# Attention units in another order: the prompt tile before the two sample tiles

## The chip, the cores and the metric

The kernel runs on one core of one Trainium2 chip. The metric is the time of one execution in device microseconds (us). TensorE is called PE, VectorE DVE, ScalarE ACT, GpSimd POOL and SyncE SP, as in the profile. A line such as L1695 is a line of the kernel before the change.

## The reference, cut to what matters

One step of a two-layer network runs over 128 prompt tokens and 256 sample tokens (width 1024, 16 heads of 64). The second layer mixes tokens by attention. Prompt tokens see prompt tokens alone. Sample tokens see a window of sample tokens, with a learned bias for each pair, and 128 cached context keys, all in one softmax:

```
def context_attention(q, k, v):            # prompt: 128 queries, 128 keys
    s = einsum('bhqd,bhkd->bhqk', q * dh ** -0.5, k)
    return einsum('bhqk,bhkd->bhqd', softmax(s), v)

def neighbourhood_attention(q, k, v, k_ctx, v_ctx, rpb_l):   # sample: 256 queries
    s_win = einsum('bhrqd,bhrkwd->bhrqkw', qg, kg) + bias     # 256 keys and a bias
    s_ctx = einsum('bhrqd,bhld->bhrql', qg, k_ctx)            # 128 context keys
    pr = softmax(concatenate([s_win, s_ctx]))
    return p_win @ v_win + p_ctx @ v_ctx

mix = merge_heads(o) @ w_o
```

The order in which tiles and heads are taken has no part in the result.

## The kernel before, in words

The tokens lie in three tiles of 128: tile 0 is the prompt, tiles 1 and 2 are the sample. Everything ahead of the attention (the first layer, then the products for Q, K and V) and everything behind it (the product with `w_o` at L1565, the residual, and an expert layer that takes the second half of the time) works on all three tiles.

Attention is cut into 48 **units**, one for a tile and a head, in the order of the list `units` (L433): tile 1, tile 2, tile 0, 16 heads each. Each engine walks through this list by itself, and semaphores tie them together.

- PE runs 51 rounds (L1733). Round u has `scores(u)`, then `turn_probs(u - 2)`, then `values(u - 3)`. For a sample unit `scores` is the bias multiplied by the identity (L1690, 256 columns), Q times the sample keys into the same place (L1692, 256 columns) and Q times the context keys (L1693, 128 columns); for a prompt unit it is one product of 128 columns (L1695). `turn_probs` transposes the probabilities in blocks of 128 by the helper at L1483: three blocks for a sample unit, one for a prompt unit. `values` multiplies each block with V (L1720). From u = 2 on `scores(u)` waits until the exponentials of unit u - 2 are done (`p_ok`).
- DVE takes each row's maximum (L1324) and copies the transposed probabilities out of PSUM (L1302).
- ACT takes the exponential (L935), with a table load ahead of the first.
- When 16 units of a tile are through, DVE scales the tile's output by the softmax sums (`output_scaled`: a reciprocal and two products, L1307 and L1309), PE transposes it in eight blocks (`turn_output`, L1483 again) and DVE copies it into `hn_t` (`output_in`, L1319). For the first two tiles of the list this stands among the units of the next tile: `output_scaled` in DVE's iterations 20 and 36, `turn_output` in PE's rounds 22 and 38, `output_in` in DVE's iterations 23 and 39. For the last tile it stands behind all units.
- The product with `w_o` waits for all three tiles (`o_ok`, 3).

The bias comes by 32 transfers from SP (L503). POOL adds a mask to it (L617) and signals `bias_ok`. PE waits for `bias_ok` at L1678, once, ahead of all units. The first two units wait for the copies of V out of PSUM as well (`v_dve_ok`, `v_ok`; ACT's at L924).

Of the kernel before, what the change touches and what calls it, by code (L numbers as in the profile page):

```python
# [35 lines left out]
TILES = (T_PROMPT + T_SAMPLE) // P  # L36
GRID_W = 64
HEADS, HD = 16, 64
# [72 lines left out]
def hybrid_step(nc, consts, x_prompt, x_sample, state_lru, cache_k, cache_v, c, c_ctx, norm1_g, norm2_g,  # L111
# [5 lines left out]
    with ctx:  # L117
# [3 lines left out]
        def sem(name):  # L121
            return ctx.enter_context(nc.semaphore(name))
# [180 lines left out]
        bias_ok = sem("bias_ok")  # L303
# [126 lines left out]
        PB = 6  # L430


        units = [(t, h) for t in (1, 2, 0) for h in range(HEADS)]  # L433

        def reverse(v):

# [603 lines left out]
        def _(dve):  # L1040
            n_chain = [0]

            def ordered(ins):

                n_chain[0] += 1
                ins.then_inc(chain_d, 1)
                dve.wait_ge(chain_d, n_chain[0])
# [157 lines left out]
            def split_low(j, s, count, pieces):  # L1205

                for n in pieces:
                    raw, high = split_piece(j, s, 0, n)
                    _, low = split_piece(j, s, 1, n)
                    dve.wait_ge(hi_ok, count + (n + 1))  # L1210
                    dve.tensor_tensor(low, raw, high.bitcast(F32), ALU.subtract).then_inc(lo_ok, 1)  # L1211
# [80 lines left out]
            for n in range(0, 6, 2):  # L1292
                f, t = n // 3, n % 3
                dve.wait_ge(v_ps, 6 * f + 3 + t + 1)
                dve.tensor_copy(v_tok[:, t, f * 512:(f + 1) * 512], ps[:, n, :]).then_inc(v_dve_ok, 1)
            def prob_turned(u):

                n = 384 if units[u][0] else P
                dve.wait_ge(pt_ps, u + 1)
                if u >= 2:  # L1300
                    dve.wait_ge(pv, u - 1)
                dve.tensor_copy(pt_buf[:, u % 2, 0:n], ps[:, 2 + u % 2, 0:n]).then_inc(pt_ok, 1)  # L1302

            def output_scaled(ti, tt):

                dve.wait_ge(pv, HEADS * (ti + 1))
                ordered(dve.reciprocal(sums[:, tt, :], sums[:, tt, :]))  # L1307
                for hf in range(2):
                    ins = dve.tensor_tensor(o_tok[ti % 2][:, 512 * hf:512 * hf + 512].rearrange("p (h d) -> p h d", d=HD),  # L1309
                                            ps[:, 4 + 2 * (ti % 2) + hf, :].rearrange("p (h d) -> p h d", d=HD),  # L1310
                                            sums[:, tt, 8 * hf:8 * hf + 8].unsqueeze(2).to_broadcast([P, 8, HD]),
                                            ALU.mult)
                ins.then_inc(on_ok, 1)

            def output_in(ti, tt):

                dve.wait_ge(ot_ps, ti + 1)
                src = ps[:, 4 + 2 * (ti % 2):6 + 2 * (ti % 2), :].rearrange("p a (c q) -> p (a c) q", q=P)
                dve.tensor_copy(hn_t[:, :, TOK[tt]:TOK[tt] + P], src[:, :, ::-1] if tt else src).then_inc(o_ok, 1)  # L1319

            for u, (t, h) in enumerate(units):
                n = 384 if t else P
                dve.wait_ge(sc_ps, u + 1)
                dve.tensor_reduce(nmx[:, u % 2, :], ps[:, u % 2, 0:n], AX_X, ALU.max, negate=True).then_inc(max_ok, 1)  # L1324
                if u >= 2:
                    prob_turned(u - 2)
                for ti, tt in enumerate((1, 2)):
                    if u == HEADS * (ti + 1) + 4:
                        output_scaled(ti, tt)
                    if u == HEADS * (ti + 1) + 7:  # L1330
                        output_in(ti, tt)
            prob_turned(len(units) - 2)
            prob_turned(len(units) - 1)
            output_scaled(2, 0)
            output_in(2, 0)
            dve.wait_ge(st_kv, 32)
            residual(2, lambda t, hf: 3 * hf + t)

# [2 lines left out]
            for n in range(0, 6, 2):  # L1341
                dve.wait_ge(hk_ps, n + 1)
                t, hf = n // 2, n % 2
# [137 lines left out]
        def _(pe):  # L1481
# [193 lines left out]
                        ins = turn(ps[:, 6 + k // 4, (k % 4) * P:(k % 4 + 1) * P], kc_tok[:, k * P:(k + 1) * P])  # L1675
                    ins.then_inc(ctx_t, 1)
            pe.wait_ge(ctx_ok, 1)
            pe.wait_ge(bias_ok, 1)  # L1678

            def scores(u):  # L1680
                t, h = units[u]
                r, ci = 64 * (h % 2), h // 2
                if u >= 2:
                    pe.wait_ge(p_ok, u - 1)
                else:
                    pe.wait_ge((v_dve_ok, v_ok)[u], 1)
                q = q_t[r:r + 64, ci, TOK[t]:TOK[t] + P]
                if t:
                    j0 = 6 * h + 2 - 2 * (t - 1)
                    pe.matmul(ps[:, u % 2, 0:256], ident, bias[:, j0:j0 + 4, :].rearrange("p a b -> p (a b)"),  # L1690
                              start=True, stop=False)
                    pe.matmul(ps[:, u % 2, 0:256], q, kk_t[r:r + 64, ci, S0:W], start=False, stop=True)  # L1692
                    ins = pe.matmul(ps[:, u % 2, 256:384], q, kc_t[r:r + 64, ci, :], start=True, stop=True)  # L1693
                else:
                    ins = pe.matmul(ps[:, u % 2, 0:P], q, kk_t[r:r + 64, ci, 0:P], start=True, stop=True)  # L1695
                ins.then_inc(sc_ps, 1)
# [36 lines left out]
            for u in range(n_units + 3):  # L1733
                if u < n_units:
                    scores(u)
                if 2 <= u <= n_units + 1:
                    turn_probs(u - 2)
                if u >= 3:
                    values(u - 3)
                for ti in range(2):  # L1740
                    if u == HEADS * (ti + 1) + 6:
                        turn_output(ti)
# [12 lines left out]
            for n in range(6):  # L1755
                t, hf = n // 2, n % 2
# [104 lines left out]
```

## Time and profile before

| | |
|---|---|
| time, median of three runs | 2035.98 us (2033.57 to 2038.91) |
| the profiled execution's own time | 2037.2 us |
| its span, first to last instruction | 2035.4 us |
| mean granted PE clock | 0.952 |
| PE busy | 1855.4 us (91%) |
| DVE, ACT, POOL busy | 864.5, 660.1, 95.6 us |
| share of the chain that ended last | PE 84%, DVE 8% |

Times in the profile are microseconds from the span's start. The granted clock of a stretch is the share of PE's 2.4 GHz that the chip let through: 1.00 is 2.4 GHz and 0.50 is 1.2 GHz; PE runs at one of these two levels at a time. Busy time of PE is modelled at its ends, so PE's rows are best compared by their starts. A bracket behind a row is the engine's idle time before it and what ended it. The attention stage runs from 809.2 us (the first scores) to 912.6 us (the start of the product with `w_o`).

### The profile page before, as it was taken

How to read it: one execution, taken by the hardware profiler on the slowest of the kernel's cores; microseconds unless marked ns; L12 is line 12 of the kernel's file. 1: busy time of each engine (PE TensorE's matmuls, PEld its weight loads, DVE VectorE, ACT ScalarE, POOL GpSimd, SP SyncE). 2: the span in 40 equal slices, each digit the busy share in tenths (PEclk: the TensorE clock that was granted, in tenths of full speed). 3: DMA queues.
4: the chain of work that ended last, by engine and by line, in shares of the span. 5: the costliest groups of instructions: out<-in, count | busy, mean ns of one | idle time of the engine just before them, and what ended most of it. 6: DMA issues, size and time to landing. Idle time of an engine off the chain costs nothing.

```text
span 2035.4 us, 20928 instructions
## 1 busy us (share of the span) xinstructions
PE 1855.4 (91%) x7812; PEld 1275.5 (63%) x7813; DVE 864.5 (42%) x1183; ACT 660.1 (32%) x980; POOL 95.6 (5%) x92
## 2 busy tenths in 40 slices
PE   6999899699999699998699999999999999999793
PEld 2444444488888698774566666666666666666562
DVE  0301720533332552441554656555555653233454
ACT  1103210433332422221344445454444442222332
POOL 2111110000000020000000000000000000000001
PEclk9999999799999799989599999999999999999897
DMA  9666657533323543103469999999999996436683
GB/s 293 215 207 207 207 207 275 171 124 124 124 73 135 90 138 115 31 1 124 175 221 299 371 304 366 306 352 332 330 348 313 359 311 211 160 120 215 230 277 114
DMA packets 359037, 436.50 MB, mean 214 GB/s; under 512 B 32332, under 2 KB 311528, under 8 KB 358968
## 3 DMA queue, kind: packets, MB, share of 16 engines
q1 hardware_dynamic: 334160, 397.44, 59.7%
q10 hardware_dynamic: 20456, 25.21, 3.6%
q0 software_dynamic: 4352, 12.88, 1.8%
q8 instruction: 50, 0.82, 0.2%
q14 instruction: 19, 0.16, 0.0%
HBM read 417.57 MB, written 17.93 MB: 214 GB/s over the span
## 4 chain that ended last, share of the span: by engine, by line
PE 84%; DVE 8%; issue 3%; ACT 2%; DMA 1%; ACTq 1%; DVEq 0%; POOL 0%; POOLq 0%
PE ps L1586 34%; PE ps L1603 16%; PE ps L1510 8%; PE ps L1551 5%; PE ps L1614 4%; PE ps L1565 4%; PE ps L1483 4%; PE ps L1653 3%; DVE split L1211 2%; PE ps L1668 2%; PE ps L1720 1%; PE ps L1692 1%; PE ps L1690 1%; DVE extra_split L1275 1%; PE ps L1545 1%
## 5 line engine op out<-in xcount | busy, mean ns | idle before, releaser
L1586 PE MATMUL ps<-split,hi_x 128*128 128x512 f32 (+1 forms) x2304 | 689.6, 384 | 25.9 <-issue 20.4
L1211 DVE TENSOR_TENSOR split<-ring,split 128x1024 fp32r<-128x1024 f32 (+1 forms) x432 | 468.8, 1130 | 111.8 <-ACT split L827 110.2
L1586 PEld LDWEIGHTS ps<-split,hi_x 128*128 128x128 f32 x2304 | 416.9, 191 | 110.7 <-issue 34.1
L1586 PE MATMUL ps<-split,lo_x 128*128 128x512 f32 (+1 forms) x1152 | 437.2, 380 | 0.0
L827 ACT ACTIVATE split<-ring 128x1024 fp32r<-128x1024 f32 (+1 forms) x432 | 389.3, 976 | 59.1 <-issue 39.1
L1603 PE MATMUL ps<-ring,work 128*128 128x512 f32 x792 | 357.9, 593 | 3.7 <-DVE work L1244 3.7
L855 ACT ACTIVATE work<-ps 128x256 f32<-128x256 f32 (+1 forms) x144 | 52.8, 367 | 658.4 <-PE ps L1586 658.3
L1586 PEld LDWEIGHTS ps<-split,lo_x 128*128 128x128 f32 x1152 | 219.8, 191 | 41.7
L1238 DVE TENSOR_TENSOR work<-work,ps 128x256 f32<-128x256 f32 (+1 forms) x144 | 57.3, 398 | 443.6 <-ACT work L855 443.6
L1603 PEld LDWEIGHTS ps<-ring,work 128*128 128x128 f32 x792 | 147.9, 189 | 150.6 <-issue 142.8
L1510 PE MATMUL ps<-ring,cond 128*2 128x256 f32 x576 | 129.2, 385 | 9.2 <-DMA ring<-in_w_mod_dram 9.2
L1551 PE MATMUL ps<-hn_t,ring 128*128 128x386 f32 x320 | 108.3, 499 | 9.6 <-DVE work L1189 6.7
L1510 PEld LDWEIGHTS ps<-ring,cond 128*2 128x2 f32 x576 | 49.0, 86 | 87.8 <-DMA ring<-in_w_mod_dram 9.5
L1551 PEld LDWEIGHTS ps<-hn_t,ring 128*128 128x128 f32 x320 | 61.6, 194 | 55.2 <-DVE work L1189 7.3
L1483 PEld LDWEIGHTS ps<-k_sb,work 128*128 128x128 f32 (+1 forms) x281 | 37.9, 140 | 85.3 <-issue 42.7
L1483 PE MATMUL ps<-k_sb,work 128*128 128x128 f32 (+1 forms) x281 | 55.8, 277 | 28.7 <-DVE work L1238 27.4
L1244 DVE COPY work<-ps 128x256 f32<-128x256 f32 (+1 forms) x108 | 43.4, 402 | 85.6 <-PE ps L1483 85.6
L1614 PE MATMUL ps<-extra_split,h_split 128*128 128x512 f32 x264 | 78.6, 397 | 0.7 <-DVE h_split L1256 0.7
L712 ACT ACTIVATE work<-ps 2x512 f32<-2x512 f32 x24 | 14.0, 586 | 160.5 <-PE ps L1510 132.0
L1653 PE MATMUL ps<-hi_x,ring_split 128*128 128x386 f32 x192 | 52.1, 350 | 8.2 <-DVE ring_split L1275 8.2
L1614 PEld LDWEIGHTS ps<-extra_split,h_split 128*128 128x128 f32 x264 | 49.1, 188 | 12.2 <-DVE h_split L1256 1.1
L1483 PE MATMUL ps<-k_sb,xn 128*128 128x128 f32 x120 | 21.9, 361 | 28.6 <-DVE xn L1082 26.3
(217 smaller groups left out, 1469.2 us busy)
## 6 DMA issues: line engine op xcount, KB each, us to landing
ring<-in_moe_w_gate_dram SPq DMA_DIRECT2D x80, 1024.0 KB, 8.1
ring<-in_moe_w_up_dram SPq DMA_DIRECT2D x80, 1024.0 KB, 10.6
ring<-in_moe_w_down_dram SPq DMA_DIRECT2D x80, 1024.0 KB, 5.8
ring<-in_w_mod_dram SPq DMA_DIRECT2D x36, 1024.0 KB, 6.1
mod_extra<-in_w_mod_dram SPq DMA_DIRECT2D x12, 1024.0 KB, 6.2
ring<-in_w_qkv_dram SPq DMA_DIRECT2D x6, 2048.0 KB, 8.9
ring<-in_w_in_dram SPq DMA_DIRECT2D x5, 2048.0 KB, 10.1
ring<-in_ffn_w_gate_dram SPq DMA_DIRECT2D x10, 1024.0 KB, 7.7
```

The source lines that it names most:

```text
L827: act.activation(high, raw, ACT.Copy).then_inc(hi_ok, 1)
L855: act.activation(buf[0][:, 0:WIDTH[j]], ps[:, 0, 0:WIDTH[j]], ACT.Silu).then_inc(silu_ok[k], 1)
L1211: dve.tensor_tensor(low, raw, high.bitcast(F32), ALU.subtract).then_inc(lo_ok, 1)
L1238: dve.tensor_tensor(buf[1][:, 0:w], buf[0][:, 0:w], ps[:, 0, w:2 * w], ALU.mult).then_inc(h_ok[k], 1)
L1483: return pe.transpose(dst, src, ident[0:src.shape[0], 0:src.shape[0]])
L1510: ins = pe.matmul(ps[0:2, 6 + s // 2, (s % 2) * 256:(s % 2 + 1) * 256], cond[:, k, :], wt[:, k, :], start=(k == 0), stop=(k == KC - 1))
L1551: ins = pe.matmul(ps[:, n % PB, 0:W], slab(F_IN + f)[:, k, m * P:(m + 1) * P], hn_t[:, k, :], start=(k == 0), stop=(k == KC - 1))
L1565: ins = pe.matmul(ps[:, bank(t, f), :], lhs[:, k, TOK[t]:TOK[t] + P], slab(n)[:, k, :], start=(k == 0), stop=(k == KC - 1))
L1586: ins = pe.matmul(ps[:, 0, 0:2 * w], xt(c_), split[:, j % 2, part, c_, 0:2 * w], start=(c_ == 0 and n == 0), stop=(c_ == KC - 1 and n == 2))
L1603: ins = pe.matmul(ps[:, 2 + 2 * k + hf, :], buf[2][:, f, :], down_raw(s, j)[:, f, hf * 512:(hf + 1) * 512], start=(j == 0 and f == 0), sto ...
L1614: ins = pe.matmul(ps[:, 2 + 2 * k + hf, :], h_split[:, part, f, :], wt[:, f, hf * 512:(hf + 1) * 512], start=(j == 0 and f == 0 and i == 0 ...
L1653: ins = pe.matmul(ps[:, n % 6, 0:W], qk_split(n, part)[:, k, :], tokens[:, k, :], start=(k == 0 and i == 0), stop=(k == KC - 1 and i == 2))
```

## The change

The list of units takes the tiles in the order 0, 1, 2: the prompt's 16 units come first. DVE's handling of the tiles' outputs follows the new order. PE's wait for `bias_ok` moves from ahead of all units into `scores`, at unit 16, the first that reads the bias. No operation is added or taken away.

```
-        units = [(t, h) for t in (1, 2, 0) for h in range(HEADS)]
+        units = [(t, h) for t in range(TILES) for h in range(HEADS)]
...
-                for ti, tt in enumerate((1, 2)):
+                for ti, tt in enumerate((0, 1)):
...
-            output_scaled(2, 0)
-            output_in(2, 0)
+            output_scaled(2, 2)
+            output_in(2, 2)
...
             pe.wait_ge(ctx_ok, 1)
-            pe.wait_ge(bias_ok, 1)
...
                 q = q_t[r:r + 64, ci, TOK[t]:TOK[t] + P]
+                if u == HEADS:
+                    pe.wait_ge(bias_ok, 1)
                 if t:
```

## Rows read from the trace of the kernel before

**Rows 1.** Cores view: core, span from first to last instruction, mean granted clock.

```profile
core 0: 2035.4 us, clock 0.952
```

**Rows 2.** Timeline of POOL, 640 to 960: start us, duration us, engine, line, work.

```profile
713.33 13.43 POOL L617 TENSOR_TENSOR work<-work,k_sb 128x6144 f32<-128x6144 f32 x1 [406.69 <-DMA work<-in_rpb_dram]
```

**Rows 3.** Timeline of all engines at the start of attention.

```profile
809.17 0.59 PE L1690 MATMUL ps<-work,k_sb 128*128 128x256 f32 x2
...
810.42 1.28 ACT L935 ACT_TABLE_LOAD   x1 [0.46 <-ACT work L924]
...
811.71 0.58 ACT L935 ACTIVATE mod_extra<-ps,work 128x384 f32<-128x384 f32 x1
...
812.44 0.70 PE L1690 MATMUL ps<-work,k_sb 128*128 128x256 f32 x2 [0.35 <-ACT mod_extra L935]
```

**Rows 4.** Timeline of PE among sample units, round 22 with the turned output included.

```profile
857.98 0.65 PE L1690 MATMUL ps<-work,k_sb 128*128 128x256 f32 x2
...
860.41 0.65 PE L1690 MATMUL ps<-work,k_sb 128*128 128x256 f32 x2
...
862.84 1.04 PE L1483 MATMUL ps<-k_sb,xn 128*128 128x128 f32 x8
...
866.10 0.65 PE L1690 MATMUL ps<-work,k_sb 128*128 128x256 f32 x2
```

**Rows 5.** Timeline of all engines, from the last sample unit into the prompt units.

```profile
885.63 0.48 PE L1695 MATMUL ps<-work 64*128 64x128 f32 x2
...
888.65 0.49 PE L1695 MATMUL ps<-work 64*128 64x128 f32 x2
...
890.78 0.49 PE L1695 MATMUL ps<-work 64*128 64x128 f32 x2
...
891.63 0.48 PE L1695 MATMUL ps<-work 64*128 64x128 f32 x2
```

**Rows 6.** The same timeline where tile 2's output is scaled and turned.

```profile
892.05 1.29 DVE L1309 TENSOR_TENSOR xn<-ps,work 128x512 f32<-128x512 f32 x2
...
892.47 0.48 PE L1695 MATMUL ps<-work 64*128 64x128 f32 x2
...
895.03 0.48 PE L1695 MATMUL ps<-work 64*128 64x128 f32 x2
...
898.05 0.48 PE L1695 MATMUL ps<-work 64*128 64x128 f32 x2
```

**Rows 7.** The same timeline, later prompt units.

```profile
902.62 0.79 PE L1695 MATMUL ps<-work 64*128 64x128 f32 x2
...
904.08 0.79 PE L1695 MATMUL ps<-work 64*128 64x128 f32 x2
```

**Rows 8.** The same timeline, from the last unit to the product with `w_o`.

```profile
907.96 1.29 DVE L1309 TENSOR_TENSOR xn<-ps,work 128x512 f32<-128x512 f32 x2
...
909.30 1.97 PE L1483 MATMUL ps<-k_sb,xn 128*128 128x128 f32 x8 [1.67 <-DVE xn L1309]
911.31 1.22 DVE L1319 COPY hn_t<-ps 128x1024 f32<-128x1024 f32 x1 [2.06 <-PE ps L1483]
912.59 5.78 PE L1565 MATMUL ps<-ring,hn_t 128*128 128x512 f32 x8 [1.32 <-DVE hn_t L1319]
```

**Rows 9.** Timeline of PE in the Q and K products, behind a pause.

```profile
727.90 0.44 PE L1653 MATMUL ps<-hi_x,extra_split 128*128 128x386 f32 x1 [2.70 <-DVE extra_split L1275]
```

**Rows 10.** PE by stretches: stretch, length, busy (instructions), granted clock, DMA share, GB/s.

```profile
729.00:732.00 3.00, 3.00 (x12) 0.51 0.00 0
...
900.00:905.50 5.50, 5.50 (x21) 0.50 0.00 0
...
912.60:916.60 4.00, 4.00 (x5) 0.50 0.00 0
...
962.50:967.50 5.00, 4.96 (x24) 0.50 0.81 296
968.00:971.00 3.00, 0.83 (x8) 1.00 0.01 3
```

## The prediction, made before the kernel was run

> **What bounds the kernel now.** I read the page first: PE is busy for 91% of the span and holds most of the chain of work that ended last, so a change counts by what it does to PE's path. The cores view gives the span, 2035.4 us [rows 1]; the execution itself took 2037.2 us, 1.8 us around the span. The change touches the attention stage alone, so I then read the timelines of that stage, 809.17 to 912.59 us [rows 3, 8], and the granted clock by stretches. Three things are to be seen there.
>
> First, a sample unit costs PE 2.43 us at the full clock (860.41 less 857.98) [rows 4]; PE hardly pauses, so this part is bound by PE. A prompt unit costs 0.85 us at the full clock (891.63 less 890.78) [rows 5] and 1.46 us at the later pace (904.08 less 902.62) [rows 7], where the stretch 900 to 905.5 shows a granted clock of 0.50, which is 1.2 GHz [rows 10].
>
> Second, the prompt units, which now come last, do not run cleanly: where DVE scales and copies tile 2's output, one step takes 2.56 us (892.47 to 895.03) and the next three take 3.02 us [rows 6]. After these stops the clock is at its lower level, and it stays there to the end of the stage and into the product: 0.50 in 912.6 to 916.6 [rows 10].
>
> Third, the bias. POOL's addition ends at 713.33 + 13.43 = 726.76 us [rows 2], 82 us before PE's first scores at 809.17 [rows 3]. The wait that is moved has long been met in either place.
>
> **The change part by part.** *The wait.* Moved to unit 16 it comes still later than 809.17; it ends nothing and nothing is queued behind it for longer. Cost and gain zero. It would cost something only if the bias came over 80 us later; the transfers and POOL's addition are not touched.
>
> *The start.* PE's third unit waits for the first exponential, and that for the table load, which ends at 810.42 + 1.28 = 811.70 whatever the order is; then the exponential of 384 columns takes 0.58, and PE goes on at 812.44 after 0.35 us of idle time [rows 3]. With 128 columns the exponential is shorter by some part of 0.58; I take 0.2, so PE goes on at 812.2. But the two units that PE has before that are now prompt units, done at about 809.17 + 2 x 0.42 = 810.0 (half a prompt unit is scores). A pause of **2.2 us** stands where 0.35 stood. In time it costs nothing by itself (-0.2 us); what it does to the clock is below.
>
> *The units at the full clock.* From 812.2 on, fourteen prompt units take 14 x 0.845 = 11.8 us. The four rounds of the turn to sample units: the turn the other way took 890.78 - 885.63 = 5.15 us for four rounds [rows 5], and both turns together hold four rounds of each kind, so this one takes 4 x (2.43 + 0.845) - 5.15 = 7.95 us. Then 27 rounds up to the start of the last unit's scores, 27 x 2.43 = 65.6 us. Both turned outputs now lie among sample units, as the first does today: two rounds with one of them took 866.10 - 860.41 = 5.69 us [rows 4], 0.83 above 2 x 2.43; two make 1.7 us. The DVE work of 1.29 and 1.22 us hides there, as today at that place. The last scores start at 812.2 + 11.8 + 7.95 + 65.6 + 1.7 = 899.25, against 904.08 today. This holds the gain: the stops at tile 2's output go (2.56 - 0.85 + 3.02 - 3 x 0.85 = 2.2 us, against 0.83 paid for a second turned output among sample units), and so do some four prompt units at 1.46 instead of 0.85.
>
> *The tail.* From the last scores to the product it is 912.59 - 904.08 = 8.51 us today, at the low clock [rows 7, 8]. The DVE links (1.29 and 1.22) stay. The eight transposes take 1.04 instead of 1.97 if the clock is full [rows 4, 8], -0.9. Three rounds with one block a unit (3.6 us of the 8.51) become three with three blocks: between 2.43 + 2 x 0.85 = 4.1 and 3 x 2.43 = 7.3; the last two have no scores, so I take 5.4, +1.8. Tail 9.4 us (8.2 to 11.4). The product starts at 908.65 instead of 912.59: **-4.0 us at the full clock**. The product's own slow start (4 us at 0.50 today) I leave as it is, since the new tail has a pause of the same kind.
>
> *The clock in the prompt units.* A pause of 2.70 us in a dense stretch was followed by 0.51 in 729 to 732 [rows 9, 10], from about a microsecond after its end. The new pause is 2.2 us, and prompt units follow it, not dense work. So I expect the fall near 813.5, after two of the fourteen units. In 900 to 905.5 prompt units ran on at 0.50 without bringing the clock back [rows 10], so the other twelve take 1.46 - 0.85 = 0.6 us more each: **+7.2 us** (0 if it never falls, 8.4 if at once).
>
> The Trainium skill (TensorE: Matmul & The Clock Gate, section "Why this matters for your kernels") warns only of idle gaps longer than this one; by it the clock would hold, and the sum would be the -4.0 of the second rival. The pause of 2.70 us, also shorter than the gap that it warns of, was followed by 0.51, so the trace does not bear it out here.
>
> *The clock in the first sample units.* No row shows a sample unit at 1.2 GHz. By the prompt units' ratio it takes 2.43 x 1.46 / 0.85 = 4.2 us, at twice the time 4.9; with 4.5 it loses 0.47 us in each microsecond spent low. How long it lasts: the product, which streams without stops, had 0.50 for 4 us [rows 10], which would cost 2.0 us; prompt units, which stop between their parts, never got it back in 5.5 us. A sample unit lies between. I take twice the product's time, 8.5 us, nearer to the dense row than to the whole of two tiles: **+4.0 us** (2.0 at the least; 32 units x 2.1 = 67 at the most).
>
> Sum: -4.0 + 7.2 + 4.0 = **+7.2 us**. On the profiled execution this is 2044.4; the median of the runs shown lies 1.2 us below it (2035.98 against 2037.2), so I forecast **2043.2 us**. With the bounds of the prompt units (6.0 to 8.4), of the first sample units (2 to 8) and of the tail, this case reaches from about 2038 to 2050. A measurement of this kernel can tell about 0.3% (6.1 us) from no change, so this case lies across that line.
>
> **The rivals.** *The clock stays low well into the sample tiles.* For it: a sample unit also has stops (a wait before L1692, the turns, the values), and prompt units at 0.50 kept it there. Against: PE has more streaming in a sample unit than in a prompt unit. If it comes back only with the first turned output, eight transposes in a row in round 22, seven units lose 2.1 us each: -4.0 + 7.2 + 14.7 = +18, 2054 us; to the end of the units it would be +70, 2106 us. What makes the middle more likely than the end is that 24 transposes alone, at 0.50 in 962.5 to 967.5, were followed by 1.00 from 968 on [rows 10].
>
> The Trainium skill (the same page, section "Part 4: PE-mode transpose") says that transposes do not bring the full clock as other PE work does; by it this rival would run to its end, 2106 us. The rows just named show the clock back after transposes alone, so I keep the middle.
>
> *The clock holds through the prompt units* (the other side: faster). Then only the -4.0 is left: 2032.0 us. It decides at the pause: if 2.2 us of idle time are not enough, or fall so that work on both sides covers them, twelve units at 0.85 and all sample units run at the full clock. For it: in 890.78 to 892.47 prompt units ran cleanly at the full pace. Against: rows 9, and that the pause is followed by the sparsest work of the stage.
>
> *The clock falls late or comes back between*: the prompt units lose half of the 7.2 and the samples the least: -4.0 + 3.6 + 2.0 = +1.6, 2037.6 us.
>
> *The change does what it says of the wait, and it is worth nothing* holds in every case, since the bias is there at 726.76.
>
> **How the numbers follow.** The forecast has 0.60: 0.37 above the line at +6.1 us and 0.23 below it. The clock low far into the samples has 0.20, all slower. The clock that holds has 0.12: 0.09 within the line, since -4.0 is less than 6.1, and 0.03 beyond it. The late fall has 0.08, within. So slower by over 0.3%: 0.57; within: 0.40; faster: 0.03. The range: 2034 leaves out most of the case that holds (0.10), 2058 leaves out the longer half of the low sample tiles (0.10).
>
> **What would show each step.** Right: PE idle for about 2.2 us after two L1695 pairs at 809 to 810; a granted clock of 0.50 in some stretch from 814 on; L1695 starts 1.46 us apart; the first L1690 at 829 to 831 and not at 824; a few L1690 steps of 4 to 5 us, then 2.43; a tail of 9 to 10 us; no wait on POOL. Wrong: L1695 steps of 0.85 throughout (the second rival), L1690 steps over 4 us past round 22 (the first), or a difference that lies outside 809 to 917.

## The result, and the profile after

The changed kernel takes 2052.39 us (median of four, 2049.87 to 2054.27), the kernel before on the same chip 2036.40 us: a ratio of 1.0078, with an interval of 1.0060 to 1.0097. It is slower by 16 us. The profiled execution took 2054.27 us, 17.1 us more than the one before. Where a kernel's executions fall into groups, they are listed below, since a ratio leaves out those more than 1.5% above the fastest of the kernel. From the first product of `scores` on, line numbers are higher by one than in the kernel before: L1690, L1695 and L1720 are now L1691, L1696 and L1721.

The cores view of after, to be held against [rows 1]:

```profile
core 0: 2052.5 us, clock 0.944
```

The timeline of after at the start of attention (start us, duration us, engine, line, work; a bracket is the idle time before and what ended it), which answers to [rows 3]:

```profile
808.19 0.49 PE L1696 MATMUL ps<-work 64*128 64x128 f32 x4
...
809.35 1.28 ACT L935 ACT_TABLE_LOAD   x1 [0.46 <-ACT work L924]
...
811.16 0.79 PE L1696 MATMUL ps<-work 64*128 64x128 f32 x2 [2.48 <-ACT mod_extra L935]
...
813.74 0.79 PE L1696 MATMUL ps<-work 64*128 64x128 f32 x2
...
815.18 0.79 PE L1696 MATMUL ps<-work 64*128 64x128 f32 x2
```

PE has done both first units' scores at 808.7 (811.16 less 2.48) and stands still for 2.48 us, where it stood for 0.35 before. From its first step after that pause on, a prompt unit's scores take 0.79 instead of 0.49, and units soon lie 1.44 us apart.

The timeline of PE further on, from the first sample unit to the first turned output, and at two later sample units, which answers to [rows 4]:

```profile
830.96 1.17 PE L1691 MATMUL ps<-work,k_sb 128*128 128x256 f32 x2
...
850.25 1.17 PE L1691 MATMUL ps<-work,k_sb 128*128 128x256 f32 x2
...
854.80 1.17 PE L1691 MATMUL ps<-work,k_sb 128*128 128x256 f32 x2
...
859.34 1.92 PE L1483 MATMUL ps<-k_sb,xn 128*128 128x128 f32 x8
861.04 0.98 PE L1691 MATMUL ps<-work,k_sb 128*128 128x256 f32 x2
...
918.10 0.65 PE L1691 MATMUL ps<-work,k_sb 128*128 128x256 f32 x2
...
920.53 0.65 PE L1691 MATMUL ps<-work,k_sb 128*128 128x256 f32 x2
```

A sample unit takes 4.55 us (854.80 less 850.25) up to the first turned output in round 22, and 2.43 us behind it. PE by stretches (stretch, length, busy with instructions, granted clock, DMA share, GB/s) shows that these two paces are the two levels of the clock:

```profile
812.00:830.00 18.00, 18.00 (x62) 0.50 0.36 109
832.00:858.00 26.00, 26.00 (x82) 0.50 0.00 0
863.00:920.00 57.00, 57.00 (x358) 1.00 0.00 1
...
930.10:933.40 3.30, 3.30 (x4) 0.50 0.00 0
```

From the pause to the turned output, some 50 us, the chip let through 1.2 GHz; in the kernel before, the sample units ran at 1.00 from the first (below, in the run with a pause in the old order). The tail, all engines, which answers to [rows 8]:

```profile
926.26 1.29 DVE L1309 TENSOR_TENSOR xn<-ps,work 128x512 f32<-128x512 f32 x2
927.61 1.09 PE L1483 MATMUL ps<-k_sb,xn 128*128 128x128 f32 x8 [1.67 <-DVE xn L1309]
928.74 1.23 DVE L1319 COPY hn_t<-ps 128x1024 f32<-128x1024 f32 x1 [1.19 <-PE ps L1483]
930.02 1.19 PE L1565 MATMUL ps<-ring,hn_t 128*128 128x512 f32 x1 [1.32 <-DVE hn_t L1319]
```

From the first scores to the product with `w_o` it is now 930.02 - 808.19 = 121.83 us, against 912.59 - 809.17 = 103.42: **18.4 us more in this stage**. So the whole loss lies where the change was made.

### The profile page after: what moved, and what is told of

Same layout as the page of the kernel before. It is cut to its first block, busy times and chain, and to the rows that moved or that the text cites. A ratio compares the mean times of both kernels' runs of the same rounds, so it can differ in the third digit from the quotient of the medians.

```text
span 2052.5 us, 20929 instructions
## 1 busy us (share of the span) xinstructions
PE 1873.2 (91%) x7812; PEld 1288.7 (63%) x7813; DVE 865.1 (42%) x1183; ACT 659.7 (32%) x980; POOL 95.6 (5%) x92
## 4 chain that ended last, share of the span: by engine, by line
PE 85%; DVE 8%; issue 3%; ACT 2%; DMA 1%; ACTq 1%; DVEq 0%; POOL 0%; POOLq 0%
PE ps L1586 34%; PE ps L1603 15%; PE ps L1510 8%; PE ps L1551 5%; PE ps L1614 4%; PE ps L1483 4%; PE ps L1565 4%; PE ps L1653 3%; DVE split L1211 2%; PE ps L1668 2%; PE ps L1721 1%; PE ps L1693 1%; PE ps L1691 1%; DVE ring_split L1275 1%; PE ps L1545 1%
## 5 line engine op out<-in xcount | busy, mean ns | idle before, releaser
L935 ACT ACTIVATE mod_extra<-ps,work 128x384 f32<-128x384 f32 (+1 forms) x48 | 24.5, 510 | 84.0 <-DVE work L1324 83.9
```

## Experiments

**Two theories.** *A*: the pause at the start loses the clock, and the loss lasts because the units behind it do not bring it back; only the first turned output does. *B*: prompt units at the head of the stage are too sparse (few and short products: 128 columns of scores and one block to turn in a unit, where a sample unit has 640 columns and three blocks) and lose it by themselves, pause or not. Beside these, the moved wait or the new order might cost time of their own. Each run is a variant of the kernel after, where nothing else is said. A filling product is one of 256 columns into a bank that nobody reads, 0.49 us of PE's time at the full clock; it adds nothing to the result. Added lines shift the line numbers of a run by a few; the shapes in a row tell which work it is.

### The pause filled

```
             for u in range(n_units + 3):
+                if u == 2:
+                    for _ in range(5):
+                        pe.matmul(ps[:, 6, 0:256], ident, k_sb[:, 0:256], start=True, stop=True)
                 if u < n_units:
                     scores(u)
```

> The changed kernel, with five products of 256 columns (identity times constants, into a PSUM bank that nobody reads then) put on TensorE between the second and the third unit, where it idles for 2.5 us. They add work and remove none. Theory A (the pause lowers the clock, and everything after it up to the first turned output runs at 1.2 GHz for that reason): the granted clock stays 1.00 from 808 to the tail; the prompt units take 0.85 us instead of 1.45 (20.0 us down to 11.8) and the rounds 16 to 22 about 16 us instead of 30.1; together 22 us less, about 2030 us, below the kernel before by 4 to 6 us. Rival B (the prompt units are too sparse and lower the clock by themselves): it falls a few microseconds later among the prompt units and comes back at the same turned output, 2045 to 2052 us. Rival C (the order or the longer tail costs the time, whatever the clock): 2052 us or a little more.

Measured: 2032.43 us (2027.73 to 2037.69, twelve executions), the kernel before 2035.98; ratio 0.9981 (0.9963 to 0.9999). The timeline of PE in this run, then its stretches:

```profile
804.47 0.49 PE L1696 MATMUL ps<-work 64*128 64x128 f32 x4
804.90 2.43 PE L1737 MATMUL ps<-k_sb 128*128 128x256 f32 x10
807.44 0.49 PE L1696 MATMUL ps<-work 64*128 64x128 f32 x2
...
819.04 0.65 PE L1691 MATMUL ps<-work,k_sb 128*128 128x256 f32 x2
```

```profile
807.44:819.00 11.56, 11.56 (x68) 1.00 0.62 190
819.04:893.00 73.96, 73.96 (x457) 1.00 0.00 1
901.40:908.00 6.60, 5.28 (x12) 0.50 0.00 0
```

The fillers stand exactly where PE waited (from the first scores to the third unit it is 2.97 us here and in after). The clock holds, and all 20 us are back. So the loss is the clock's, and the pause sets it off. The stage takes 904.62 - 804.47 = 100.15 us. Only the tail falls to 0.50 here, which makes its eight transposes 1.97 instead of 1.09; with these at the full clock the new order takes 99.27, some **99.3 us**.

### The table loaded early

A one-column exponential on ACT behind its copies of the context keys moves the table load of 1.28 us ahead of the stage.

```
+                    act.activation(small[:, 24:25], zeros[:, 0:1], ACT.Exp)
```

> The changed kernel, with one exponential of a single column on ScalarE ahead of its last copies of V, so that the table load of 1.28 us is done early. The pause of TensorE shrinks from 2.5 to about 1.2 us. Theory A leaves two outcomes: if a pause of 1.2 us still lowers the clock, the time is 2052 less 1.3, about 2051 us; if it does not, about 2052 - 22 - 1.3 = 2029 us. A pause this short stood nowhere in the two traces, so I hold both as likely. Rival B: 2045 to 2051. Rival C: 2051 us.

Measured: one execution at 2030.5, three at 2049.4 to 2053.9, four at 2083.6 to 2091.0 us; the median of all is 2068.74. The ratio of the first two groups together, 1.0041 (0.9998 to 1.0084), says little. The profiled execution is one of the middle group. PE's pause there, and its stretches:

```profile
810.82 0.49 PE L1697 MATMUL ps<-work 64*128 64x128 f32 x2 [1.20 <-ACT mod_extra L936]
```

```profile
810.80:814.30 3.50, 3.48 (x20) 1.00 1.04 345
814.50:830.00 15.50, 15.50 (x53) 0.50 0.29 85
```

Halving the pause, from 2.48 to 1.20 us, does not save the clock; it falls 3.5 us behind the pause. By itself this run does not tell a short pause from bare prompt units (theory B): runs below lose the clock at such a place with no pause at all. Every execution comes with its mean granted clock, and that sorts them: 0.955 for the first, 0.945 to 0.947 for the middle group, 0.926 to 0.929 for the last. The last group lies some 33 us above the middle one, which is sixteen sample units at 2.12 us (4.55 less 2.43), so it fits a clock that comes back at the second turned output, in round 38, instead of the first. A trace of that comes below.

### A pause in the old order

Three more copies on ACT ahead of the exponentials, in the kernel **before**, make PE wait there too.

```
+            for _ in range(3):
+                ordered(act.activation(xn[:, 0:768], k_sb[:, 0:768], ACT.Copy))
```

> The kernel before, in its own order of tiles, with three copies of 768 columns on ScalarE (into a tile that nobody reads then) between its copies of V and the first exponential: some 2.2 us that do nothing but make TensorE pause for about 2.5 us behind its first two units, as in the changed kernel. No prompt unit is near. Theory A (the pause alone lowers the clock, and sample units at 1.2 GHz do not bring it back): 0.50 from a few microseconds behind the pause to the first turned output in round 22; some twenty rounds at 4.55 instead of 2.43 us, 42 us, and the pause itself 2.2: about 2080 us. Rival B (the sparse prompt units behind the pause are needed): only the 2.2 us, 2038 us.

Measured: 2086.61 us (2078.39 to 2087.61); ratio 1.0246 (1.0226 to 1.0266). Its timeline of PE (L1692 is the bias's product here, L1690 in the kernel before), and its stretches:

```profile
815.73 1.22 PE L1692 MATMUL ps<-work,k_sb 128*128 128x256 f32 x2 [2.97 <-ACT mod_extra L937]
...
909.85 1.91 PE L1485 MATMUL ps<-k_sb,xn 128*128 128x128 f32 x8
...
914.61 0.65 PE L1692 MATMUL ps<-work,k_sb 128*128 128x256 f32 x2
```

```profile
815.00:909.00 94.00, 93.27 (x306) 0.50 0.05 15
914.00:934.00 20.00, 20.00 (x128) 1.00 0.00 1
```

The same stretch of the kernel before, where PE had paused for 0.35 us:

```profile
809.20:890.00 80.80, 80.45 (x498) 1.00 0.11 33
```

This is the plainest pair of the study. No prompt unit stands behind the pause here: 2.6 us more of idle time cost some 50 us, and theory A is enough for that. And the same sample units run for 94 us at 0.50 or for 80 us at 1.00, busy with hardly a break both times, and stay at the level at which they start. In these two traces a sample unit neither loses the clock nor brings it back.

### The turned output eight rounds later

```
-                    if u == HEADS * (ti + 1) + 6:
+                    if u == HEADS * (ti + 1) + (14, 6)[ti]:
```

DVE's two steps for the first tile move by eight as well.

> The changed kernel, with the first tile's output scaled, turned and copied eight rounds later (DVE's iterations 28 and 31 instead of 20 and 23, TensorE's round 30 instead of 22). The work is the same. Theory A, second part (sample units at 1.2 GHz do not bring the clock back, the eight transposes of the turned output do): 0.50 lasts until about round 30, eight more units at 4.55 instead of 2.43 us, 17 us more: about 2069 us, with the rise just behind the eight transposes. Rival D (the clock comes back by itself after some 30 us of sample units, and the turned output stood there by chance): the rise stays near 862 us and the time at about 2052 us. Rival C: 2052 us.

Measured: 2070.84 us (2068.60 to 2072.13); ratio 1.0170 (1.0139 to 1.0202). PE's timeline, and its stretches:

```profile
888.21 1.17 PE L1691 MATMUL ps<-work,k_sb 128*128 128x256 f32 x2
892.75 1.92 PE L1483 MATMUL ps<-k_sb,xn 128*128 128x128 f32 x8
...
897.74 0.65 PE L1691 MATMUL ps<-work,k_sb 128*128 128x256 f32 x2
```

```profile
830.00:892.00 62.00, 62.00 (x203) 0.50 0.00 0
897.00:940.00 43.00, 42.97 (x279) 1.00 0.00 1
```

The clock comes back behind the eight transposes at their new place too, within some 2 us: eight units more at 2.12 us are 17 us, and the run is 18.5 us above after. So it is the turned output that ends the low stretch in these two kernels, not the time passed nor the number of sample units. It does not end it in every execution, as a run below shows.

### Twelve filling products ahead of the first sample unit

The same product, twelve times, at `u == HEADS`.

> The changed kernel, with twelve products of 256 columns put on TensorE ahead of unit 16's scores, the first sample unit. The pause at the start stays. They add about 5 us of work. Theory A (TensorE is at 1.2 GHz from the pause on, and only streaming without stops brings it back): the prompt units stay at 1.45 us, the clock is back within or just behind the twelve products, and the rounds 16 to 22 take about 16 us instead of 30.1; less about 14, plus about 5: some 2043 us. Rival E (it is the turned output as such, with DVE's part, that ends the slow stretch, not streaming): the slow rounds last to round 22, and the time is 2052 + 5 = 2057 us.

Measured: 2048.64 us (2045.18 to 2050.42); ratio 1.0068 (1.0052 to 1.0083). PE by stretches, the second and third within the twelve products:

```profile
815.00:830.00 15.00, 15.00 (x53) 0.50 0.27 78
830.53:834.60 4.07, 4.07 (x11) 0.50 0.00 0
834.80:837.80 3.00, 3.00 (x15) 1.00 0.00 0
```

Unbroken products bring the clock back as the transposes do, and the sample units then keep it. The stage is 7.6 us shorter than in after (923.35 - 809.12 = 114.23 us). Of this, 1.4 us is no work of the fillers: up to them it took 21.41 us (830.53 less 809.12) against 22.77, because in this execution the fall came later behind the same pause:

```profile
812.09 0.48 PE L1696 MATMUL ps<-work 64*128 64x128 f32 x2 [2.48 <-ACT mod_extra L935]
...
814.68 0.79 PE L1696 MATMUL ps<-work 64*128 64x128 f32 x2
```

The other 6.2 us are the 14.4 us that the low clock costs the sample units in after (table below), less 7.3 us for the fillers (837.83 less 830.53, the first 4 us of it at the low clock; 5 had been expected) and 0.9 us for the tail's transposes, which run at 0.50 here. The median of the whole is only 3.8 us shorter; what takes back the rest lies outside the stage and was not traced. Preventing the fall with products that fit into idle time is worth far more than mending it.

### The wait ahead of all units again

```
             pe.wait_ge(ctx_ok, 1)
+            pe.wait_ge(bias_ok, 1)
...
-                if u == HEADS:
-                    pe.wait_ge(bias_ok, 1)
```

> The changed kernel, with TensorE's wait for the bias put back ahead of all units: the change's order alone. The bias is there some 80 us before. Every theory of the clock: 2052 us, as the changed kernel, within 0.2%. Only if the place of the wait counts (for instance because the wait inside a unit stops weights from being loaded ahead) would it differ by more.

Measured: 2052.24 us (2050.64 to 2056.11); ratio 1.0078 (1.0047 to 1.0109), that of after. The wait is worth nothing in either place; the order is the whole change.

### The prompt tile in the middle

The list of units takes the tiles 1, 0, 2, with the wait ahead.

> The changed kernel with the tiles in the order 1, 0, 2 (the wait for the bias ahead of all units again, since the first unit reads it). Half the change: the stage starts with sample units, so no long pause at the start, but prompt units still stand ahead of a sample tile. Theory A alone (the pause at the start is the cause): the clock is full for the whole first tile. The prompt units then carry tile 1's scaled and turned output and its stops, as tile 2's in the kernel before, where the clock fell some 10 us behind the first prompt unit. If it falls there as well, the last tile starts slow and stays so up to its turned output in round 38: some six or seven units at 4.55, 14 us more, about 2050 us; if it does not fall, 2030 to 2036 us. Rival B: 2050 us or more.

Measured: ten executions, two at 2023.8 and 2029.7 (mean clock 0.956 and 0.957), six at 2044.7 to 2054.7 (0.944 to 0.947), two at 2065.6 and 2072.3 (0.934 to 0.935); median 2047.53. The ratio of 1.0028 (0.9994 to 1.0061) mixes the first two groups. The profiled execution took 2045.59. Its stretches of PE:

```profile
838.00:845.40 7.40, 7.40 (x50) 1.00 0.00 0
848.00:861.00 13.00, 13.00 (x46) 0.50 0.00 1
...
892.00:915.00 23.00, 23.00 (x151) 1.00 0.00 1
```

Here the first units are sample units, so the long pause is not there; the clock falls in the prompt units where the first tile's output is scaled and turned (between 845.4 and 848.0, with the eight transposes from 846.58 on), the stop of [rows 6], and is back only behind the second turned output, which started at 889.42. In the kernel before a like fall costs little, because only the last prompt units and the tail come after it. What decides is thus not where PE stops but what comes behind the stop.

### Pause and tail filled

To the five products in the pause this adds four ahead of the last turned output and three ahead of the product with `w_o`, where PE waits for DVE.

```
+            pe.wait_ge(o_ok, 2)
+            for _ in range(4):
+                pe.matmul(ps[:, 6, 0:256], ident, k_sb[:, 0:256], start=True, stop=True)
             turn_output(2)
+            for _ in range(3):
+                pe.matmul(ps[:, 6, 0:256], ident, k_sb[:, 0:256], start=True, stop=True)
             pe.wait_ge(o_ok, 3)
```

A first form had three products in the pause, not five, and the early table load.

> A version that is meant to be faster than both: the changed kernel with the table load early, three filling products of 256 columns in what is left of the pause (1.2 us), and seven more in TensorE's two waits of the tail, four ahead of the last turned output and three ahead of the product with w_o. Theory A: full clock from 808 us to the product; against the kernel with the filled pause (2032.4 us) 1.3 us less for the table and about 2 us less for a product that starts at the full clock: about 2029 us. If the clock falls among the prompt units all the same, 2050 us.

Measured for that form: eight executions at 2021.1 to 2029.8 (mean clock 0.956 to 0.959), four at 2045.1 to 2051.0 (0.945 to 0.947); median 2027.21, ratio 0.9999 (0.9967 to 1.0030) over both groups.

> After, with five products of 256 columns in the pause (as in the run with the filled pause, about 2.4 us of PE work in place of idle time), and with four such products ahead of the last turned output and three ahead of the product with w_o, where PE waits for DVE (about 1.3 us and 1.2 us of idle time there). If the pause is what loses the clock at the start, and the stops of the tail are what loses it at the product (0.50 for 6.8 us from 901.35 in the run with the filled pause, a loss of about 3 us), this gives 2032.4 less 3, about 2029 us, and every execution near it. If the early table load is what the run with all fillers owed its time to, about 2032, as with the filled pause alone.

Measured for the form with five and no early load: 2028.52 us; ten executions at 2023.8 to 2032.1, two at 2082.9 and 2084.5 (0.929 and 0.930). The ratio of the ten is 0.9957 (0.9940 to 0.9974). The profiled execution is one of these two. Its stretches of PE, and its timeline at the second turned output:

```profile
807.00:812.40 5.40, 5.28 (x28) 1.00 0.88 274
812.60:826.00 13.40, 13.40 (x48) 0.50 0.28 80
...
864.00:928.00 64.00, 64.00 (x213) 0.50 0.00 0
934.00:960.00 26.00, 25.97 (x168) 1.00 0.00 1
```

```profile
930.05 1.92 PE L1483 MATMUL ps<-k_sb,xn 128*128 128x128 f32 x8
...
934.25 0.65 PE L1691 MATMUL ps<-work,k_sb 128*128 128x256 f32 x2
```

So theory B holds in part: with the pause filled, the clock can still fall among prompt units that run at their full pace. And the first turned output (855.76 here) does not always bring it back: this execution waited for the second. The sum agrees: eleven prompt units at 0.6, and 7 + 16 sample units at 2.12, are 55 us, and 2028.5 + 55 is 2084.

### Fillers among the prompt units too

```
+                if u in (4, 7, 10, 13):
+                    pe.matmul(ps[:, 6, 0:256], ident, k_sb[:, 0:256], start=True, stop=True)
```

> The run with pause and tail filled, and one more product of 256 columns in each of the rounds 4, 7, 10 and 13, among the prompt units. Of that run ten executions lay near 2028 and two at 2083 to 2084, and the trace of one of those two has the clock falling at 812.5 among prompt units that run at their full pace, with no pause before it. If the prompt units' own sparseness loses the clock there, four products among them (4 x 0.49 = 2.0 us) hold it: 2028.5 plus 2.0, about 2030.5 us in every execution. If the loss comes from somewhere else, executions at 2045 to 2085 appear again, in about the same share.

Measured: 2030.70 us, all twelve executions at 2024.95 to 2036.06 (mean clock 0.955 to 0.959); ratio to before 0.9970 (0.9957 to 0.9984). Its stretches of PE, over the prompt units, and over the sample units with the tail:

```profile
812.85:826.40 13.55, 13.55 (x77) 1.00 0.55 170
826.40:911.00 84.60, 84.57 (x528) 1.00 0.00 1
```

By their times and mean clocks, 30 of 36 executions of the three kernels with the pause filled but bare prompt units kept the clock at the head of the stage; here 12 of 12 did, at the price expected. That fits the prompt units' own sparseness as the cause of the other six, but does not show it: the run with the pause filled alone also kept it in 12 of 12.

Counted in the same way over all runs of the new order, the pause is much the stronger of the two: with 2.48 us of it 16 of 16 executions lost the clock (after, the late turn, the twelve products, the wait ahead), with 1.20 us 7 of 8, with the pause filled 6 of 36, and with the prompt units filled too 0 of 12. The version with both filled beats both kernels, by 5.1 us over before.

### The old order with its stops filled

In the kernel **before**, one filling product (two in round 39) ahead of the scores in each of the rounds 38 to 44, and the seven of the tail. The eight go into the place that the scores then overwrite.

> The order of before, with eight products of 256 columns among the prompt units around tile 2's output (rounds 38 to 44, 8 x 0.49 = 3.9 us, of which some 0.8 us lies in idle time of PE), and the same seven products in the tail. If the old order at the full clock costs what the prediction reckons (4.0 us of loss to the lower clock and the stops, of it 4 x 0.6 us of prompt units, 0.9 us of transposes and about 2 us of the product at the lower clock), the fillers return about 5.3 us for 3.1 paid: 2036 less 2.2, about 2034 us, and the new order with its fillers (about 2029) stays about 5 us ahead. If the orders are worth the same once the clock is kept, both come out within 2 us of each other.

Measured: 2032.17 us (2028.34 to 2038.13, twelve executions); ratio 0.9983 (0.9968 to 0.9998). Its stage takes 907.51 - 805.00 = 102.51 us with the clock at 1.00 throughout. From the scores of round 37 to those of round 45 it takes 11.77 us (887.46 to 899.23); the kernel before takes 8.11 us to those of round 44 (891.63 to 899.74), 8.96 with one more step of 0.85. So the eight fillers add 2.8 us. The seven of the tail cost nothing: DVE's copy into `hn_t` ends at 906.23 + 1.23 = 907.46, and the product starts at 907.51. Without the eight, the old order at the full clock would take 99.7 us, and the new one takes 99.3 (the run with the prompt units filled agrees: 911.09 - 809.88 = 101.21 us, less four products of 0.49). The 3.65 us between the two filled kernels is thus mostly the fillers that the old order needs. At the full clock the two orders are worth the same within half a microsecond, as far as these single traces tell.

## Why the prediction was right, and where it was not

The sign was right, and the time, 2052.4 against a forecast of 2043.2, lies within the range, though past the 2050 to which the forecast's own case was to reach. What came is the first rival (2054), for which the range had left room: the mechanism was the forecast's, and one term was put at less than a third of its size. Term by term, in the stage:

| term | predicted us | measured us | from |
|---|---|---|---|
| at the full clock | -4.0 | -4.2 | 99.27 less 103.42 |
| prompt units at the low clock | +7.2 | +8.2 | 22.77 (830.96 - 808.19) less 14.57 in the run with the pause filled |
| sample units at the low clock | +4.0 | +14.4 | 99.06 (930.02 - 830.96) less 84.70 in that run, its transposes at 1.09 |
| sum | +7.2 | +18.4 | 121.83 less 103.42 |

**The wait** cost nothing, as said. **The pause** was put at 2.2 us and is 2.48. **The fall** was there at the first step behind the pause (811.16, 0.79 us), not at 813.5, so all fourteen units behind it were slow: nearly the upper bound of that term, 8.4. This differs between executions: behind the same pause of 2.48 us the late turn fell at once too (0.79 at 808.22), but the run with the wait ahead had two prompt units and the run with twelve products three at the full pace first, which is about the forecast's timing. **The tail** was put at 9.4 us and took 930.02 - 920.53 = 9.5.

**The sample units** are the step that failed. One takes 4.55 us at 1.2 GHz; 4.5 had been taken. But the low stretch among them was put at 8.5 us, twice what the product needs, on the argument that a sample unit lies between the two, nearer to the dense row. It lasted 30.1 us (830.96 to 861.04), until the first turned output; the same rounds take 16.1 us in the run with the pause filled (819.04 to 835.16), so 14.0 of the 14.4 us lie there. The error was to place a sample unit on a scale between two rows, when no row showed one at 1.2 GHz. The kernel before shows sample units at 1.00 for 80 us; that marks them as work that keeps the full clock, not as work that brings it. The run with a pause in the old order shows the difference: at 0.50 they stayed there for 94 us.

The Trainium skill (TensorE: Matmul & The Clock Gate, section "Why this matters for your kernels") gives keeping TensorE continuously busy as the way to the full clock. By it the forecast's short stretch, or a shorter one, would have come true. In the run with a pause in the old order PE was busy for 93.27 of 94.00 us and stayed at 0.50, so PE's busy row in the profile doesn't tell whether the clock will come back; the measurement decides.

The Trainium skill (the same page, section "Part 4: PE-mode transpose") says that transposes do not bring the full clock as other PE work does; by it the rival would have run to 2106. These runs do not bear it out: in after, and in the runs with the late turn and with the pause in the old order, the level rose within some 2 us behind the eight transposes of a turned output. The first turned output of the run with pause and tail filled (855.76) did not bring it back, so how surely transposes do is open.

**The -4.0** was right in size. The prediction gave two reasons, stops that go (2.2 us, against 0.83) and work that no longer runs at the lower clock. It is nearly all the second. At the full clock the old order takes 99.7 us; 3.7 of the 4.2 us is the lower clock of the old order's last prompt units and tail, as the run with filled stops shows. So nearly all of the difference between the two kernels is the clock: in before it is lost late, with little behind it, and in after early, with two tiles behind it.

**What stays open.** Why the fall comes at once in some executions and up to 2 us later in others. Why some executions with a filled pause lose the clock among bare prompt units and most do not, and why in some the first turned output does not bring it back. For the groups of executions without a trace, the mean granted clock and the time fit this account; where in them it fell was not seen.

## What to carry to other kernels

Before reordering work on TensorE, look for the pauses that the new order makes and at what stands behind them: a pause of 2.5 us ahead of sparse work cost 20 us (what filling it gave back), and one of 3 us ahead of work that had always run at the full clock cost 50. That a stretch runs at 1.00 in a trace says that it keeps the clock, not that it would win it back; find the next unbroken run of products or transposes behind a pause, count everything up to it at the lower level, and more if it should fail to bring the clock back, as it did in one trace here. Where the pause can't go, a few products of no use in it (0.49 us each, hidden by the wait) were the cheap remedy.

## What the runs showed of the hardware

- One and the same sequence of sample units runs at 1.00 for 80 us or at 0.50 for 94 us, depending on the level at which it starts.
- Eight transposes in a row were followed by the full clock (859.34, then 1.00), and so were filling products without a break (1.00 from 834.8 on, within the twelve), where 26 us of sample units had not been. In one trace eight transposes (855.76) were followed by 0.50 up to the next turned output.
- The same kernel can take 2028 or 2084 us, with a mean granted clock of 0.958 or 0.929. In the trace of the longer one a single fall among prompt units accounts for the difference. The median of such a kernel says little without its groups.
